# Writing the result in eight transfers as its tiles are finished, in a two-block network on one core

## The chip, the cores and the metric

One core of a Trainium2 chip runs the whole program in one launch. The metric is the device time of one execution in microseconds; the median of several runs is given. Everything below is float32 data; the matrix products are made of three products of a rounded high part and a low part each.

## The reference

Two blocks of two layers each run one after the other on a sequence of 512 positions with 1024 features. The first block has a short convolution mixer, an RWKV-7 mixer and two squared-ReLU MLPs under adaptive modulation; the second has a gated delta rule mixer, a stick-breaking attention with shared keys and values, and two SwiGLU layers. What matters here is the last step of the last layer: the SwiGLU's down projection is added to the residual stream, and the stream is the result.

```python
def swiglu(x, w_gu, w_down):
    g, u = jnp.split(x @ w_gu, 2, axis=-1)
    return (jax.nn.silu(g) * u) @ w_down

        # second_block, the end of each layer
        h = h + swiglu(rms_norm(h, ffn_norm[layer]), ffn_w_gu[layer], ffn_w_down[layer])
    return h
```

## The kernel before

The residual stream stands in on-chip memory as X, with 128 partitions, 8 tiles (KT) of 512 positions (T): tile m holds features 128 m to 128 m + 127 for all positions. X stays there from the load at the start to the store at the end. The result in main memory, `out`, has the same layout (128, 8, 512), so a partition's 8 tiles are 16 KB in a row, and one tile is 2 KB of each.

Weights come in chunks through three buffers ST on SP's queue (`sync_load`, L394), in the order that `order()` writes down. ScalarE makes the high part WH of a chunk (L403), VectorE the low part WL (L411), and TensorE multiplies (L680, L681 and L686 for high by high, high by low, low by high). A buffer of ST is loaded anew when the low part of the chunk before it in that buffer is made; WH and WL of chunk j are made when the products of chunk j - 3 are done.

The last stage is the second half of the last SwiGLU's down projection, tag `dn11`: eight chunks of 704 KB, one for each output tile m, with 11 contraction tiles of the gated values GH and GL. For each m TensorE sums 33 products into one accumulator, and VectorE adds it to X (L734 in `vector_residual`, the branch without a modulation column) and counts the step ("dn11", m) in the tally `res`. The order of the tiles is 0 to 7. Behind the last weight load in SP's program stand the wait for ("dn11", 7), the one store of X (L3076, with the semaphore s_out), and the wait for its landing; after that the engines meet and the program ends. Each engine runs its own program in order, and a wait stops all that stands behind it on that engine. On SP nothing stands behind the last weight load but this.

Of the kernel before, what the change touches and what calls it, by code (L numbers as in the profile page):

```python
# [14 lines left out]
KT = 8  # L15
# [213 lines left out]
def build(nc, x, cols, tab, w, lo2, out):  # L229
    ctx = ExitStack()  # L230
    with ctx:
        at = [SCRATCH + 128]

        def place(name, shape, dt, off=None):
            size = 4 * int(np.prod(shape[1:]))
            if off is None:
                off = at[0]
                at[0] += (size + 31) // 32 * 32
            return nc.alloc_sbuf_tensor_at(name, shape, dt, offset=off)

        X = place("X", [P, KT, T], F32)
# [48 lines left out]
        def semaphore(name):  # L290
            return ctx.enter_context(nc.semaphore(name))
# [4 lines left out]
        s_lo, s_g2, s_gt, s_out = semaphore("s_lo"), semaphore("s_g2"), semaphore("s_gt"), semaphore("s_out")  # L296
# [3 lines left out]
        def tally(name):  # L300
            tallies.append(Tally(semaphore(name)))
            return tallies[-1]
# [7 lines left out]
        norm_vec, out_vec, res = tally("norm_vector"), tally("out_vector"), tally("residual_added")  # L310
# [74 lines left out]
        def sync_load(e, pos):  # L385
            name, i = sched[pos]
            _, kt, c = STREAM[name]
            if pos >= 3:
                before, b = sched[pos - 3]
                if before == "ada":  # L390
                    e.wait_ge(*ada.at(b, 3))
                else:
                    e.wait_ge(*lo.at(number[before, b]))
            e.dma_start(ST[:, pos % 3, 0:kt * c], w[name][i]).then_inc(s_st[pos % 3], 16)  # L394
# [543 lines left out]
        def load_first(e, d, k):  # L938
            src = w["ada"].rearrange("(b h) p f -> b h p f", h=2)[0:4, k // 4, :, 512 * (k % 4):512 * (k % 4) + 512]
            src = src.rearrange("(c d) p f -> p c d f", d=2)[:, :, d, :]  # L940
            e.dma_start(halved(W0[:, k, :], d), src).then_inc(s_ad[d][k], 16)
# [2109 lines left out]
        def sync_program(e):  # L3051
            e.dma_start(CC[:, :], cols).then_inc(s_cols, 16)
            for k in range(4):
                load_first(e, 0, k)
            for pos in range(len(sched)):
                if sched[pos] == ("lwa", 0):
                    e.dma_start(LO2[:, :], lo2[:, 0, :]).then_inc(s_lo, 16)
                    e.dma_start(TB2[:, :], tab[:, NMAIN:NMAIN + 384]).then_inc(s_lo, 16)
                if sched[pos] == ("wo", 0):
                    e.wait_ge(*mm.at("v", 7))  # L3060
                    e.dma_start(LG2[:, :, :], lo2[:, 1:3, :]).then_inc(s_g2, 16)
                    e.wait_ge(*scan_mm.at("g", 7))
                if sched[pos] == ("wo", 1):
                    e.wait_ge(*scan_mm.at("y0", 7))
                    e.wait_ge(*scan_vec.at("mq", 7, 1))
                if sched[pos] == ("gin", 4):
                    e.wait_ge(*mm.at("down11", 7))
                    e.dma_start(TG2[:, :], tab[:, NMAIN:NTAB]).then_inc(s_gt, 16)
                if sched[pos] == ("so", 2):
                    e.wait_ge(*att_vec.at("low", 7))  # L3070
                sync_load(e, pos)
                if pos < 2:
                    for k in (range(4, 8), range(8))[pos]:
                        load_first(e, pos, k)
            e.wait_ge(*res.at("dn11", 7))
            e.dma_start(out, X[:, :, :]).then_inc(s_out, 16)  # L3076
            e.wait_ge(s_out, 16)

        for program in (tensor_program, scalar_program, vector_program, pool_program, sync_program):
            program(Dry())  # L3080
# [4 lines left out]
        @block.sync  # L3085
        def _(e):
            sync_program(Engine(e))
# [102 lines left out]
```

## Time and profile before

| | us |
|---|---|
| runs | 3031.82, 3033.35, 3038.51 |
| median | 3033.35 |
| span of the profiled execution, first to last instruction | 3027.8 |
| TensorE busy in it | 2896.0 (96%) |
| VectorE busy | 1602.0 (53%) |
| ScalarE busy | 1050.7 (35%) |

The time that lies around the span of the profiled execution is not in the trace; the median of the runs is 5.5 us above that span. The whole of main memory's traffic is 265.01 MB read and 2.10 MB written, and the 2.10 MB are the result. The times in the views are microseconds from the span's start. "PE" is TensorE, "DVE" VectorE, "ACT" ScalarE, "SPq" the queue of SyncE from which transfers are issued; "landing" is when a transfer's semaphore has its full count.

### The profile page before, as it was taken

The page shows a single profiled execution, that of the slowest core. Times are in us where ns is not written, and L with a number is a line of the kernel's source. Part 1 is how long each engine was busy: PE and PEld are TensorE (multiplying, and loading weights), DVE is VectorE, ACT ScalarE, POOL GpSimd, SP SyncE. Part 2 cuts the span into 40 slices and gives each one's busy share as a digit, 9 for nine tenths or more (in the row PEclk, how much of TensorE's full clock was granted, in tenths as well). Part 3 has the DMA queues.
Part 4 walks back from the last instruction along what each step waited for, and adds up shares of the span by engine and source line. Part 5 has one row for each costly group of instructions (what it writes and reads, how often), then busy time and mean ns, then how long its engine had stood idle before and what let it go on. Part 6 is the DMA issues. An engine that isn't in the chain of part 4 may idle for free.

```text
span 3027.8 us, 47939 instructions
## 1 busy us (share of the span) xinstructions
PE 2896.0 (96%) x21558; PEld 2342.8 (77%) x21558; DVE 1602.0 (53%) x2261; ACT 1050.7 (35%) x1351; POOL 176.1 (6%) x143
## 2 busy tenths in 40 slices
PE   6999999989999989999989999899999998999999
PEld 4887888768788877888766666678888786788887
DVE  6766555274477754323276666554344557554342
ACT  3225324253222224324243233242222447542221
POOL 0010000110222200000200000010000000000000
PEclk8999999999999999999999999899999999999999
DMA  6554545221000022222211111022322220222321
GB/s 245 208 185 150 195 179 182 102 72 54 16 3 4 4 99 84 98 97 98 94 56 43 43 43 43 15 89 89 108 93 81 98 84 1 84 95 71 120 80 66
DMA packets 41853, 270.19 MB, mean 89 GB/s; under 512 B 4400, under 2 KB 4656, under 8 KB 13488
## 3 DMA queue, kind: packets, MB, share of 16 engines
q1 hardware_dynamic: 41360, 264.54, 24.5%
q8 instruction: 169, 2.77, 0.4%
q10 hardware_dynamic: 288, 2.59, 0.2%
q14 instruction: 36, 0.29, 0.0%
HBM read 265.01 MB, written 2.10 MB: 88 GB/s over the span
## 4 chain that ended last, share of the span: by engine, by line
PE 86%; DVE 8%; ACT 4%; issue 1%; DMA 1%; POOL 0%; SPq 0%; DVEq 0%; ACTq 0%
PE ps L680 21%; PE ps L681 20%; PE ps L686 20%; PE ps L2167 6%; PE ps L2946 1%; PE ps L1710 1%; PE ps L1727 1%; PE ps L1721 1%; PE ps L2854 1%; DVE WL L411 1%; PE ps L2276 1%; PE ps L2333 1%; PE ps L478 1%; PE ps L2327 1%; PE ps L2302 1%
## 5 line engine op out<-in xcount | busy, mean ns | idle before, releaser
L680 PE MATMUL ps<-HH,WH 128*128 128x512 f32 x1928 | 767.9, 398 | 23.7 <-ACT HH L657 23.7
L681 PE MATMUL ps<-HH,WL 128*128 128x512 f32 x1928 | 756.6, 392 | 0.0
L686 PE MATMUL ps<-HL,WH 128*128 128x512 f32 x1928 | 731.3, 392 | 1.7 <-DVE HL L632 1.7
L411 DVE TENSOR_TENSOR WL<-ST,WH 128x2048 fp32r<-128x2048 f32 (+3 forms) x230 | 464.6, 2021 | 233.3 <-ACT WH L403 233.1
L403 ACT ACTIVATE WH<-ST 128x2048 fp32r<-128x2048 f32 (+1 forms) x211 | 383.5, 1817 | 320.6 <-PE ps L686 285.7
L680 PEld LDWEIGHTS ps<-HH,WH 128*128 128x128 f32 x1928 | 365.9, 190 | 107.6 <-issue 29.7
L686 PEld LDWEIGHTS ps<-HL,WH 128*128 128x128 f32 x1928 | 365.2, 189 | 81.3 <-DVE HL L632 4.5
L681 PEld LDWEIGHTS ps<-HH,WL 128*128 128x128 f32 x1928 | 366.4, 190 | 79.0 <-issue 3.8
L680 PE MATMUL ps<-GH,WH 128*128 128x512 f32 x928 | 361.7, 390 | 0.0
L681 PE MATMUL ps<-GH,WL 128*128 128x512 f32 x928 | 361.0, 389 | 0.0
L686 PE MATMUL ps<-GL,WH 128*128 128x512 f32 x928 | 359.8, 389 | 0.0
L686 PEld LDWEIGHTS ps<-GL,WH 128*128 128x128 f32 x928 | 174.2, 188 | 36.3
L681 PEld LDWEIGHTS ps<-GH,WL 128*128 128x128 f32 x928 | 174.2, 188 | 36.1
L680 PEld LDWEIGHTS ps<-GH,WH 128*128 128x128 f32 x928 | 174.2, 188 | 35.8
L731 DVE SCALAR_TENSOR_TENSOR X<-ps,MOD,X 128x512 f32<-128x512 f32 x48 | 35.8, 749 | 198.0 <-PE ps L686 198.0
L539 POOL TENSOR_TENSOR ACC<-ACC,TMP 128x512 f32<-128x512 f32 x43 | 57.4, 1334 | 1326.6 <-ACT TMP L528 1326.3
L976 DVE TENSOR_TENSOR GL<-TMP,GH 128x512 fp32r<-128x512 f32 x64 | 44.3, 692 | 169.2 <-ACT GH L969 169.2
L2167 PE MATMUL ps<-HH,WH 128*128 128x512 f32 x256 | 118.8, 464 | 2.9 <-ACT UU L2183 2.9
L467 DVE SCALAR_TENSOR_TENSOR ADA<-ST,SM,ADA 128x512 f32<-128x512 f32 x140 | 107.9, 771 | 4.3
L2167 PE MATMUL ps<-HL,WH 128*128 128x512 f32 x256 | 102.8, 402 | 0.0
L2167 PE MATMUL ps<-HH,WL 128*128 128x512 f32 x256 | 102.6, 401 | 0.0
L734 DVE TENSOR_TENSOR X<-X,ps 128x512 f32<-128x512 f32 x48 | 32.6, 685 | 129.6 <-PE ps L686 129.6
(382 smaller groups left out, 3560.0 us busy)
## 6 DMA issues: line engine op xcount, KB each, us to landing
ST<-w_m SPq DMA_DIRECT2D x64, 1024.0 KB, 4.9
ST<-w_gu SPq DMA_DIRECT2D x44, 1024.0 KB, 4.8
ST<-w_ada SPq DMA_DIRECT2D x40, 1024.0 KB, 6.3
ST<-w_dn SPq DMA_DIRECT2D x32, 704.0 KB, 4.0
ST<-w_gin SPq DMA_DIRECT2D x16, 1024.0 KB, 4.8
ST<-w_cin SPq DMA_DIRECT2D x12, 1024.0 KB, 5.1
ST<-w_rkv SPq DMA_DIRECT2D x12, 1024.0 KB, 4.7
W<-w_ada SPq DMA_DIRECT2D x16, 512.0 KB, 13.1
```

The lines of the kernel that those rows point to most:

```text
L403: e.activation(WH[:, j % 3, 0:n], ST[:, pos % 3, 0:n], ACT.Copy).then_inc(*hi.up(j))
L411: o = e.tensor_tensor(WL[:, j % 3, cut], ST[:, pos % 3, cut], WH[:, j % 3, cut].bitcast(F32), ALU.subtract)
L467: e.scalar_tensor_tensor(out=ADA[:, d, :], in0=tile[:, q, :], scalar=cc, in1=ADA[:, d, :], op0=ALU.mult, op1=ALU.add).then_inc(*ada.up(n, q))
L478: o = e.matmul(ps[:, q:q + 1], acc[:, 128 * q:128 * q + 128], tb("ones")[:, 0:1], start=True, stop=True)
L539: e.tensor_tensor(sums_of(t)[:, :], sums_of(t)[:, :], tmp.tile(("square", t, k)), ALU.add).then_inc(*sumsq.up(t, k))
L680: e.matmul(ps[:, :], wh[:, k, cs], H[:, k, :], start=(k == 0), stop=False)
L681: e.matmul(ps[:, :], wl[:, k, cs], H[:, k, :], start=False, stop=False)
L686: o = e.matmul(ps[:, :], wh[:, k, cs], L[:, k, :], start=False, stop=(k == kt - 1))
L731: e.scalar_tensor_tensor(out=X[:, m, :], in0=ps[:, :], scalar=gcol(m), in1=X[:, m, :], op0=ALU.mult, op1=ALU.add).then_inc(*res.up(tag, m))
L734: e.tensor_tensor(X[:, m, :], X[:, m, :], ps[:, :], ALU.add).then_inc(*res.up(tag, m))
L976: e.tensor_tensor(GL[:, m, :], tmp.tile((tag, m)), GH[:, m, :].bitcast(F32), ALU.subtract).then_inc(*out_vec.up(tag, m))
L2167: o = e.matmul(ps[:, :], a[:, k, c0:c0 + P], b[:, k, :], start=(k == 0 and part == 0), stop=(k == KT - 1 and part == 2))
```

## The change

SP's program behind the last weight load. Instead of one wait for the last residual addition and one store of all of X, there are eight waits, one for each tile's addition, with a store of that tile behind each; the last wait is for the landing of all eight. The tile's store reads 2 KB of each partition and writes 2 KB rows, 16 KB apart, in `out`.

```diff
@@ -3072,9 +3072,10 @@
                 if pos < 2:
                     for k in (range(4, 8), range(8))[pos]:
                         load_first(e, pos, k)
-            e.wait_ge(*res.at("dn11", 7))
-            e.dma_start(out, X[:, :, :]).then_inc(s_out, 16)
-            e.wait_ge(s_out, 16)
+            for m in range(KT):
+                e.wait_ge(*res.at("dn11", m))
+                e.dma_start(out[:, m, :], X[:, m, :]).then_inc(s_out, 16)
+            e.wait_ge(s_out, 16 * KT)
```

## Rows read from the trace of the kernel before

**Rows 1.** The page: its head and the engines' busy time.

```profile
span 3027.8 us, 47939 instructions
PE 2896.0 (96%) x21558; PEld 2342.8 (77%) x21558; DVE 1602.0 (53%) x2261; ACT 1050.7 (35%) x1351; POOL 176.1 (6%) x143
```

**Rows 2.** The chain that ended last, its last pieces: start, length, what.

```profile
3020.14 0.24 PE ps L686
...
3020.41 0.69 DVE X L734
```

**Rows 3.** The timeline: first, second and last addition (VectorE), and SP's store.

```profile
2968.05 0.69 DVE L734 TENSOR_TENSOR X<-X,ps 128x512 f32<-128x512 f32 x1 [3.13 <-PE ps L686]
2975.53 0.69 DVE L734 TENSOR_TENSOR X<-X,ps 128x512 f32<-128x512 f32 x1 [4.38 <-PE ps L686]
...
3020.41 0.69 DVE L734 TENSOR_TENSOR X<-X,ps 128x512 f32<-128x512 f32 x1 [6.79 <-PE ps L686]
3021.12 0.35 SPq L3076 DMA_DIRECT2D out<-X  x1
```

**Rows 4.** SP's waits from 2900 on: total, times, longest.

```profile
SPq L3076 <- DVE X L734: 42.1, 1, 42.1
SPq L231 <- DMA out<-X: 5.9, 1, 5.9
```

**Rows 5.** The list of DMA issues: count, KB each, median us to landing.

```profile
out<-X SPq DMA_DIRECT2D x1, 2048.0 KB, 6.3
...
TG<-tab SPq DMA_DIRECT2D x1, 256.0 KB, 2.6
...
TB<-tab SPq DMA_DIRECT2D x1, 192.0 KB, 5.9
```

**Rows 6.** Windows at the store's events; last columns: clock, DMA share, GB/s.

```profile
3021.12:3021.96 0.84, 0.00 (x0) 0.00 (x0) 0.00 (x0) 0.00 (x0) 0.00 (x0) 1.00 0.00 0
3021.96:3026.44 4.48, 0.00 (x0) 0.00 (x0) 0.00 (x0) 0.00 (x0) 0.00 (x0) 0.69 1.11 468
...
3027.06:3027.40 0.34, 0.00 (x0) 0.00 (x0) 0.00 (x0) 0.00 (x0) 0.00 (x0) 0.50 0.00 0
```

**Rows 7.** The last weight load: SP's timeline, and its landing time by line.

```profile
2978.66 0.33 SPq L394 DMA_DIRECT2D ST<-w_dn  x1
DMA to landing us min/median/max: 4.1/4.1/4.1
```

**Rows 8.** Windows by tile, first column PE busy (and matmuls), then as above.

```profile
2968.05:2975.53 7.48, 7.48 (x34) 6.19 (x33) 2.32 (x3) 1.38 (x1) 0.00 (x0) 1.00 0.35 113
2975.53:2983.01 7.48, 7.48 (x34) 6.19 (x33) 2.31 (x3) 1.38 (x1) 0.00 (x0) 1.00 0.30 96
2983.01:2990.49 7.48, 7.48 (x34) 6.19 (x33) 2.31 (x3) 1.38 (x1) 0.00 (x0) 1.00 0.00 0
2990.49:2997.97 7.48, 7.48 (x34) 6.19 (x33) 2.32 (x3) 1.38 (x1) 0.00 (x0) 1.00 0.01 2
```

**Rows 9.** ScalarE's timeline: the last weight chunk's high part.

```profile
2998.03 1.38 ACT L403 ACTIVATE WH<-ST 128x1408 fp32r<-128x1408 f32 x1 [6.10 <-PE ps L686]
```

**Rows 10.** Windows at the events of the 256 KB load TG.

```profile
1509.81:1510.76 0.95, 0.83 (x2) 0.00 (x0) 0.75 (x1) 0.16 (x1) 0.00 (x0) 1.00 0.00 0
1510.76:1512.00 1.24, 0.62 (x2) 0.30 (x2) 0.00 (x0) 1.22 (x3) 0.08 (x1) 1.00 0.73 211
1512.00:1512.40 0.40, 0.40 (x2) 0.00 (x0) 0.00 (x0) 0.40 (x1) 0.40 (x1) 1.00 0.00 0
```

**Rows 11.** SP's timeline around the 192 KB load TB.

```profile
540.98 0.33 SPq L394 DMA_DIRECT2D ST<-w_m  x1
541.35 0.43 SPq L3057 DMA_DIRECT2D LO<-lo  x1
541.83 0.43 SPq L3058 DMA_DIRECT2D TB<-tab  x1
```

## The prediction

> **What bounds the kernel now.** I read the views from the whole to the end of the run. First the page's head and its busy shares: TensorE is busy for 96% of the span, no other compute engine for more than 53% [rows 1]. So a change in transfers can gain only where TensorE has already stopped, or where it waits for data; the diff touches only what SyncE (SP) does behind the last weight load, which points to the end.
>
> Then the chain of waits there. It runs through TensorE without a break up to 3020.38, through one VectorE addition of 0.69 us, and stops at its end, 3021.10 [rows 2]. The span ends at 3027.8 [rows 1]. The reader is to see that the last 6.7 us hold no work of a compute engine: this tail is all that the change can shorten.
>
> What fills it is one line of SP's timeline and two of its waits: the store of the whole result is issued at 3021.12, 0.02 us after the addition; SP had waited for it for 42.1 us, and then waits 5.9 us more for its landing [rows 3, 4]. The list of issues gives 2048 KB and 6.3 us from issue to landing [rows 5].
>
> The windows cut at the store's own events show its parts. A packet is put down at its start in that view. Nothing starts for 0.84 us after the issue; all 2.1 MB start within the next 4.48 us, at a DMA share of 1.11, so that an engine is busy for 4.48 x 1.11 = 4.97 us; and there is nothing any more for 0.34 us before SP goes on at 3027.40 [rows 6]. With 0.84 us ahead of the move and 0.34 us behind, the move itself is 6.28 - 0.84 - 0.34 = 5.10 us, of which 4.97 is busy time.
>
> **The change, part by part.** *Removed:* the wait for the last addition alone, and the 2048 KB store behind it. *Added:* eight waits on SP, each for one residual addition, and eight stores of 256 KB, 128 rows of 2 KB each. *Moved:* seven eighths of the bytes, from behind the last addition to where their tiles are done. No compute engine waits for a store and none gets a new instruction, and the tiles of X are written for the last time by these additions.
>
> *The first seven stores.* The additions come every 7.48 us, the first at 2968.05, the eighth at 3020.41 [rows 3] (eight rows; five in between follow the same step). SP can't turn to a store before it has issued its last weight load, at 2978.66 plus 0.33 us of issue [rows 7]. By then tiles 0 and 1 are done (2968.74 and 2976.22), so stores 0 and 1 go out back to back at about 2979.0 and 2979.4, and stores 2 to 6 at some 0.02 us behind their additions, 7.48 us apart. A store costs SP 0.35 us of issue [rows 3], seven cost 2.4 us, in time in which SP sits idle today (42.1 us of it). Queued behind SP's new waits are only the later stores; the last load stands ahead of all of them. I cost these seven at nothing. Two covers carry that. First, the DMA engines stand nearly empty in all five tile times from 2983.01 on (share 0.00 or 0.01; five rows, of which two stand), and TensorE works through a tile in 7.48 us, with 34 matmuls, where a weight load moves beside it (share 0.35 and 0.30) as where nothing does [rows 8]: transfers beside the matmuls don't slow TensorE. Were that cover gone, each per cent of 7 x 7.48 = 52 us would cost 0.5 us. Second, the last weight load shares the DMA engines with stores 0 and 1. It lands after 4.1 us, at 2982.8, and ScalarE reads it only at 2998.03, released by TensorE [rows 7, 9]: 15 us of slack. Two stores move 512 KB, at the big store's rate 5.10 / 4 = 1.3 us at most of delay.
>
> *The eighth store.* It is issued at 3021.12 as today, with nothing of the other seven in front of it, since the seventh went out 7.48 us earlier. Its landing time is the one unknown that matters. The part that doesn't hang on size is 0.84 + 0.34 = 1.18 us. The bytes are an eighth: 5.10 / 8 = 0.64 us, if rows of 2 KB move like rows of 16 KB. Sum 1.82 us. From the other side, the nearest row of the same shape is a load, 256 KB in 128 rows of 2 KB, alone on the queue: 2.6 us [rows 5]; its windows show 0.95 us to its first packet, 1.24 us of packets at a share of 0.73, and 0.4 us after [rows 10]. The difference is that its engines stood idle for a quarter of the move; their busy time, 1.24 x 0.73 = 0.91 us, is above the 0.64 us of the big store too. Ends: 1.8 us and 2.6 us. I take 2.0 us, nearer to the store, since it has the same direction, the same issuer and the same memory as the new one, plus 0.2 us for the smaller rows. Below the lower end lies only a move of no length, 1.2 us.
>
> The Trainium skill has a price for the same thing (DMA: Bandwidth & Descriptors, section Anatomy of one DMA): some 2.0 us fixed plus the bytes at 436 GB/s, stated for transfers that GpSimd issues. My estimate from it is 2.6 us for 256 KB and 6.8 us for 2 MB, so a gain of 4.2 us; the trace has 6.3 us for the second, with 1.2 us where the page has 2.0.
>
> *The sum.* 6.28 - 2.0 = 4.28 us off the tail, which goes from 6.7 to 2.4 us; what is late next is TensorE's last matmul, which nothing here moves. The profiled span becomes 3027.8 - 4.3 = 3023.5 us. The median of the runs shown is 3033.35, 5.5 us above that span; I take the difference as work around the span that stays. Predicted: 3033.35 - 4.3 = 3029.0 us, 0.14% less. With the bounds 2.6 and 1.2 us the gain is 3.7 to 5.1 us, so 3028.3 to 3029.7.
>
> About 0.2%, 6.07 us, is what a measurement of this kernel can tell from no change. The whole landing that the change can shorten is 6.28 us, so no size of the eighth store's cost makes this a clear gain: it is real, but within the bound.
>
> **The rivals.**
>
> (A) The forecast: the tail shrinks by 3.7 to 5.1 us. For it: the tail is bytes for 5.1 of its 6.7 us. 3029.0 us.
>
> (B) The tail doesn't shrink with the bytes. A 192 KB load took 5.9 us to land [rows 5], nearly as long as the 2048 KB store. If the small store does that, the gain is 0.4 us: 3033.0 us. Against it: that load was issued right behind loads of 1024 and 512 KB (540.98 and 541.35, itself at 541.83) [rows 11] and waited its turn behind them; the eighth store has an empty queue. The same time comes out if something around the span hid the landing all along.
>
> (C) Slower: the stores' fixed parts come one after the other at the end. Eight times 1.18 us and 5.10 us of bytes are 14.5 us where 6.28 stand now: 8.3 us more, 3041.6 us, 0.27% slower. It decides if a store takes longer than the 7.48 us between tiles, so that the queue backs up, or if SP reaches its first store only at the end. Against it: the same shape landed in 2.6 us, and SP is free from 2979.0 on. The Trainium skill (DMA: Bandwidth & Descriptors, section Rules for kernel authors) advises to coalesce many small transfers into one large one, which would speak for this rival; by the rows it applies to transfers that something waits for, and here only one is waited for.
>
> (D) The change doesn't do what it says: the early stores disturb what they run beside, by more than they save. At 4.3 us this needs matmuls 8% longer over 52 us, or the last load more than 15 us late. The tile times with and without transfers are equal [rows 8]. Priced at the point of balance: 3033.4 us.
>
> **How the numbers follow.** A 0.86, B 0.09, C 0.03, D 0.02. The predicted time is A's. The shown runs of before lie between 3031.82 and 3038.51, a scatter as large as the gain. For the range I take the lowest run less A's largest gain, 3031.8 - 5.1 = 3026.7, at the lower end; above, it reaches past B's 3033.0 to D's 3033.4. What is left out is C and a high scatter of the median. Chances: to be faster by over 6.07 us, a gain of 4.3 us needs scatter of 1.8 us more on top of it, somewhat beyond the 1.5 us by which the lowest run lies under the median: 0.14. Slower by over 0.2% is C and a part of D: 0.04. Within 0.2%: 0.82.
>
> **What the profile of the changed kernel would show.** Eight issues of 256 KB by SP, two at about 2979.0 and 2979.4, the others 7.48 us apart, the last 0.02 us behind the last addition. The last landing some 2.0 us after its issue: under 2.6 A holds, near 6 it is B. The seven tile times still 7.48 us: longer ones are D. The last load still landing far ahead of 2998.03. A span near 3023.5 us. The prediction is wrong if the span falls and the time doesn't, which puts the end outside the span, or if the last store's landing holds time that no byte explains.

## The result, and the profile after

| | before, us | after, us |
|---|---|---|
| median of 12 runs each | 3032.59 | 3024.16 |
| lowest to highest | 3024.14 to 3038.76 | 3019.26 to 3028.72 |
| span of the profiled execution | 3027.8 | 3023.5 |

The ratio of the times is 0.9971, with a 95% interval of 0.9958 to 0.9984: faster by 0.29%, where 0.14% was forecast, and the median lies 2.5 us under the lower end of the stated range. The profiled span fell by 4.3 us, to the 3023.5 us that were forecast. That the two spans differ by just this is luck, as single executions of one kernel lie further apart than that (below); what can be read from a trace is its tail, behind the last addition. The question of the experiments is where the rest of the 8.4 us between the medians comes from.

The head of the page of the kernel after, beside [rows 1]:

```profile
span 3023.5 us, 47946 instructions
PE 2897.5 (96%) x21558; PEld 2345.2 (78%) x21558; DVE 1601.5 (53%) x2261; ACT 1050.6 (35%) x1351; POOL 176.1 (6%) x143
```

Seven instructions more, the same busy times; what is shorter is no engine's work. The timeline of the kernel after, beside [rows 3]: the last load and the first stores, the last addition and the last store.

```profile
2978.61 0.33 SPq L394 DMA_DIRECT2D ST<-w_dn  x1
2978.98 5.03 SPq L3077 DMA_DIRECT2D out<-X  x3
...
3020.36 0.69 DVE L734 TENSOR_TENSOR X<-X,ps 128x512 f32<-128x512 f32 x1 [6.79 <-PE ps L686]
3021.08 0.33 SPq L3077 DMA_DIRECT2D out<-X  x1
```

In this profiled execution the last addition starts within 0.05 us of where it did before; from its start to the span's end it was 7.4 us and is 3.1 us. This tail, unlike the span, is the same within 0.1 us in other executions. Head and last addition of one more execution of the kernel before (tail 7.3 us), and of one more of the kernel after (3.1 us):

```profile
span 3025.9 us, 47939 instructions
3018.56 0.69 DVE L734 TENSOR_TENSOR X<-X,ps 128x512 f32<-128x512 f32 x1 [6.79 <-PE ps L686]
```

```profile
span 3018.7 us, 47946 instructions
3015.61 0.69 DVE L734 TENSOR_TENSOR X<-X,ps 128x512 f32<-128x512 f32 x1 [6.79 <-PE ps L686]
```

The windows cut at the last store's events, beside [rows 6] (last columns: clock, DMA share, GB/s):

```profile
3021.08:3021.90 0.82, 0.00 (x0) 0.00 (x0) 0.00 (x0) 0.00 (x0) 0.00 (x0) 1.00 0.00 0
3021.90:3022.75 0.85, 0.00 (x0) 0.00 (x0) 0.00 (x0) 0.00 (x0) 0.00 (x0) 1.00 0.82 308
3022.75:3023.10 0.35, 0.00 (x0) 0.00 (x0) 0.00 (x0) 0.00 (x0) 0.00 (x0) 1.00 0.00 0
```

The parts ahead of the move and behind it are what they were, 0.82 and 0.35 us where 0.84 and 0.34 stood. The move is 0.85 us for 256 KB, with 0.85 x 0.82 = 0.70 us of it busy. SP's waits and the list of issues, beside [rows 4] and [rows 5]:

```profile
SPq L3077 <- DVE X L734: 39.4, 6, 7.1
SPq L231 <- DMA out<-X: 1.7, 1, 1.7
```

```profile
out<-X SPq DMA_DIRECT2D x8, 256.0 KB, 2.0
```

The wait for the landing is 1.7 us where it was 5.9. The windows by tile, beside [rows 8]; the cuts are 0.05 us off this execution's additions:

```profile
2975.53:2983.01 7.48, 7.48 (x35) 6.20 (x34) 2.31 (x3) 1.38 (x1) 0.00 (x0) 1.00 0.43 100
2983.01:2990.49 7.48, 7.48 (x35) 6.20 (x34) 2.31 (x3) 1.38 (x1) 0.00 (x0) 1.00 0.27 101
2990.49:2997.97 7.48, 7.48 (x35) 6.20 (x34) 2.31 (x3) 1.38 (x1) 0.00 (x0) 1.00 0.10 37
```

A store moves beside the matmuls now (share 0.27 and 0.10 in the last two rows, where 0.00 and 0.01 stood), and the clock, the busy time and the step of 7.48 us are the same. The last load did feel stores 0 and 1; by line and by ScalarE's timeline, beside [rows 7] and [rows 9] (the second row is that of the eight stores):

```profile
DMA to landing us min/median/max: 5.1/5.1/5.1
DMA to landing us min/median/max: 2.0/2.0/5.6
```

```profile
2997.98 1.38 ACT L403 ACTIVATE WH<-ST 128x1408 fp32r<-128x1408 f32 x1 [6.10 <-PE ps L686]
```

It lands 5.1 us after its issue where it took 4.1, at 2983.7, and is read 14 us later, when TensorE releases ScalarE as before. A store right behind that load takes up to 5.6 us to land where one on an empty queue takes 2.0, and nothing waits for it.

One reading tells where the other 4 us were not: every run's time is its span plus 1.74 to 1.89 us, in all 207 runs, of all kernels below, whose spans are listed. What lies around the span is thus 1.8 us, before and after the change. By that, the profiled execution of the kernel before was a run of about 3027.8 + 1.8 = 3029.6 us, 3 to 4 us quicker than the medians shown.

### The profile page after: what moved, and what is told of

The parts are those of the page before. It is cut to its first block, busy times and chain, and to the rows that moved or that the text cites. A ratio compares the mean times of both kernels' runs of the same rounds, so it can differ in the third digit from the quotient of the medians.

```text
span 3023.5 us, 47946 instructions
## 1 busy us (share of the span) xinstructions
PE 2897.5 (96%) x21558; PEld 2345.2 (78%) x21558; DVE 1601.5 (53%) x2261; ACT 1050.6 (35%) x1351; POOL 176.1 (6%) x143
## 4 chain that ended last, share of the span: by engine, by line
PE 86%; DVE 8%; ACT 4%; issue 1%; DMA 1%; POOL 0%; SPq 0%; DVEq 0%; ACTq 0%
PE ps L680 21%; PE ps L681 20%; PE ps L686 20%; PE ps L2167 6%; PE ps L2946 1%; PE ps L1727 1%; PE ps L1710 1%; PE ps L1721 1%; PE ps L2854 1%; DVE WL L411 1%; PE ps L2276 1%; PE ps L478 1%; PE ps L2333 1%; PE ps L2327 1%; PE ps L2302 1%
```

## The experiments

Two theories. Theory 1: the change is worth the 4.3 us in the tail and nothing else; the rest of the difference of the first medians is scatter between executions, which goes with how long TensorE's clock stands at its low level. Theory 2: some 4 us more come from somewhere else, ahead of the tail or by an effect that the trace's tail doesn't hold.

**The same kernels again.** No edit: the changed kernel three more times, the kernel before once as if it were a change.

> The changed kernel once more. Theory 1 (the change is worth the 4.3 us of the tail and nothing else; the rest of the 8.4 us between the medians is scatter, made by how long TensorE's clock is granted low in a run): ratio near 0.9986, and among its runs about 3 us more time for each 0.001 less of mean granted clock. Theory 2 (some 4 us more come from a place outside the tail): ratio near 0.9971 again, and lower times than the kernel before by some 8 us at the same mean clock.

> The kernel before, unchanged, measured as if it were a change. Both theories: a ratio of 1.000; it shows how wide the scatter is and which granted clock goes with which time. Theory 1: at the same mean granted clock its runs are 4.3 us longer than those of the changed kernel. Theory 2: some 8 us longer.

> The changed kernel a third time, for the size of the gain: two measurements gave 8 us and 2.5 us between the means. Theory 1 (4.3 us in the tail, the rest scatter from the granted clock): all its runs together, against all runs of the kernel before, give 4.3 us within their error of about 1 us. Theory 2 (some 8 us): 8 us.

> The changed kernel once more, beside the next one. Theory 1 (4.3 us): some 4 us under the kernel before, within an error of about 1.6 us for this measurement alone. Theory 2: 8 us.

| | ratio to the kernel before | 95% interval |
|---|---|---|
| after, the first measurement | 0.9971 | 0.9958 to 0.9984 |
| after, again | 0.9991 | 0.9978 to 1.0004 |
| after, third | 0.9991 | 0.9978 to 1.0004 |
| after, fourth | 0.9984 | 0.9973 to 0.9996 |
| before, measured as a change | 1.0008 | 0.9993 to 1.0022 |

By means the four differences are 8.1, 3.2, 2.5 and 4.8 us (the second against all 47 runs of the kernel before that stand beside it, of which the table's ratio takes 35). In the last row the kernel before differs from itself by 2.8 us, so a single row says little. All 48 runs of the changed kernel have a mean of 3026.9 us, all 110 runs of the kernel before beside them 3031.2 us: 4.25 us, with a standard error of 0.8 us from the two scatters, so 2.7 to 5.8 us and a ratio of 0.9986. That is theory 1; 8 us is outside. The first measurement is part of this sum, and it raised the question: the three repeats alone give 3.5 us with a standard error of 0.9, so 1.8 to 5.3 us, which holds the 4.3 of the tail and not 8. The first measurement's interval ends just short of 0.9986. Its twelve runs had a mean granted clock of 0.9808, all 48 had 0.9796.

The runs' mean granted clock tells where the scatter goes. Means of the runs with a clock that is listed (98 before, 48 after; three of the levels):

| mean granted clock | before: runs, us | after: runs, us |
|---|---|---|
| 0.982 | 6, 3024.8 | 8, 3020.6 |
| 0.980 | 22, 3029.1 | 10, 3026.7 |
| 0.977 | 14, 3036.5 | 9, 3032.8 |

Within one kernel 0.005 of clock go with 12 us, 2.3 to 2.5 us for each 0.001 (I had expected 3), so the first measurement's 0.0012 above the mean of the 48 go with some 2.8 us. Side by side the kernels differ by 4.2, 2.4 and 3.7 us, and by 3.3 us when one slope is laid through all the runs, not by 8. This comparison comes out low: in the idle tail of the kernel before the clock stands at 0.69 on average, over 6.7 us in which no engine computes, and in that of the profiled kernel after at 1.00. That lowers the mean clock of the kernel before by 0.0007 and costs it no time. By the slope it hides some 1.6 us, an estimate. The tail of before in one window, clock third from the end:

```profile
3021.12:3027.78 6.66, 0.00 (x0) 0.00 (x0) 0.00 (x0) 0.00 (x0) 0.00 (x0) 0.69 0.74 315
```

The profiled executions show the scatter inside a run. Windows of the kernel before and after in the gated delta rule's stretch and behind it (PE busy and matmuls first; clock third from the end):

```profile
1560.00:1620.00 60.00, 57.16 (x528) 40.84 (x528) 39.17 (x82) 20.88 (x30) 4.03 (x4) 1.00 0.15 54
...
1960.00:2040.00 80.00, 77.78 (x358) 60.76 (x359) 43.88 (x57) 30.61 (x35) 7.77 (x6) 1.00 0.23 80
```

```profile
1560.00:1620.00 60.00, 57.22 (x488) 41.00 (x489) 36.61 (x76) 20.18 (x29) 3.29 (x3) 0.94 0.15 54
...
1960.00:2040.00 80.00, 77.78 (x359) 60.74 (x360) 43.92 (x57) 30.60 (x35) 7.80 (x6) 1.00 0.23 80
```

The same instructions of VectorE, of the kernel before and of the kernel after:

```profile
1559.43 1.54 DVE L2449 SCALAR_TENSOR_TENSOR v<-UU,CC,v 128x512 f32<-128x512 f32 x2
...
1609.50 0.15 DVE L2463 TENSOR_SCALAR GC<-ps 128x4 f32<-128x4 f32 x1
...
2038.90 2.29 DVE L411 TENSOR_TENSOR WL<-ST,WH 128x2048 fp32r<-128x2048 f32 x1 [1.11 <-ACT WH L403]
```

```profile
1561.76 1.54 DVE L2449 SCALAR_TENSOR_TENSOR v<-UU,CC,v 128x512 f32<-128x512 f32 x2
...
1614.93 0.15 DVE L2463 TENSOR_SCALAR GC<-ps 128x4 f32<-128x4 f32 x1
...
2038.85 2.29 DVE L411 TENSOR_TENSOR WL<-ST,WH 128x2048 fp32r<-128x2048 f32 x1 [1.11 <-ACT WH L403]
```

The mean clock of 0.94 is that of a clock at its low level (0.50) for 12% of these 60 us, 7 us, where the kernel before had 1.00 throughout. The kernel after was 2.3 us behind at the start (L2449) and 5.4 us behind at L2463, and TensorE got through 488 matmuls where 528 went through; by 2038.9 the kernel before had lost as much elsewhere, and the two are level. No code differs in all of this. So in a single stretch two executions drift apart by 3.1 us, not much less than the gain. Clock and time go together over the runs listed (the correlation is -0.95 in either kernel); no run here set the clock by hand, and why it falls in one execution and not in the next is open.

**More tail on purpose.** The kernel before stores the whole result a second time behind the first landing.

```diff
             e.wait_ge(s_out, 16)
+            e.dma_start(out, X[:, :, :]).then_inc(s_out, 16)
+            e.wait_ge(s_out, 32)
```

> The kernel before with its tail made longer on purpose: after the landing of the one store, the whole result is stored again. Theory 1 (a microsecond of tail is a microsecond of time): 6.3 us in the profile's tail and in the time, ratio 1.0021, and 10.5 us between this and the changed kernel. Theory 2 (a change of the tail moves the time by twice what the profile shows): 12 us, ratio 1.004.

The timeline of SP in it:

```profile
3019.85 0.35 SPq L3076 DMA_DIRECT2D out<-X  x1
3026.14 0.34 SPq L3078 DMA_DIRECT2D out<-X  x1
```

The second store is issued 6.29 us behind the first. The ratio is 1.0017 (1.0007 to 1.0028), by means 5.4 us with a standard error of 1.3 us, and 10.2 us to the changed kernel beside it (3038.3 and 3028.1 us). That fits a microsecond of time for a microsecond of tail; twice as much, 1.004, is outside the interval.

**The waits without the stores.** Eight waits, one store of the whole result behind them (the edit is shown against the changed kernel).

```diff
             for m in range(KT):
                 e.wait_ge(*res.at("dn11", m))
-                e.dma_start(out[:, m, :], X[:, m, :]).then_inc(s_out, 16)
-            e.wait_ge(s_out, 16 * KT)
+            e.dma_start(out, X[:, :, :]).then_inc(s_out, 16)
+            e.wait_ge(s_out, 16)
```

> The eight waits, but one store of the whole result behind the last of them. Theory 1: only the bytes left at the end count, so the tail is that of the kernel before (7.4 us from the end of the last matmul to the end of the span) and the ratio 1.000. Theory 2, in the form that SP's longer program or its waits change something before the tail: a gain of some 4 us, ratio 0.9986, with the tail unchanged.

1.0001 (0.9987 to 1.0015), and by its list of issues the landing of before:

```profile
out<-X SPq DMA_DIRECT2D x1, 2048.0 KB, 6.3
```

SP's waits and its longer program show no change by themselves; a gain of 4 us from them, 0.9986, was one form of theory 2 and lies just outside the interval.

**Two stores in place of eight.** Shown against the changed kernel.

```diff
-            for m in range(KT):
-                e.wait_ge(*res.at("dn11", m))
-                e.dma_start(out[:, m, :], X[:, m, :]).then_inc(s_out, 16)
-            e.wait_ge(s_out, 16 * KT)
+            e.wait_ge(*res.at("dn11", 6))
+            e.dma_start(out[:, 0:7, :], X[:, 0:7, :]).then_inc(s_out, 16)
+            e.wait_ge(*res.at("dn11", 7))
+            e.dma_start(out[:, 7, :], X[:, 7, :]).then_inc(s_out, 16)
+            e.wait_ge(s_out, 32)
```

> Two stores in place of eight: tiles 0 to 6 in one behind the seventh addition, tile 7 behind the eighth. Theory 1: only the store behind the last addition counts, so the profile's tail, from the end of the last matmul to the end of the span, is 3.1 us as with eight stores, and the gain is 4.3 us, ratio 0.9986. If the early start of the stores is what gives more than the tail, less than with eight: a ratio between 0.9986 and 1.000.

Its head and its list of issues; the last addition starts at 3017.45:

```profile
span 3020.6 us, 47940 instructions
```

```profile
out<-X SPq DMA_DIRECT2D x1, 1792.0 KB, 5.7
out<-X SPq DMA_DIRECT2D x1, 256.0 KB, 2.0
```

The end is the one of eight stores: 2.0 us of landing, 3.1 us from the start of the last addition. The ratio, 0.9993 (0.9979 to 1.0007), is too wide to tell 0.9986 from 1.000; the trace's tail does. Only the store behind the last addition counts for it.

**Eight stores, all at the end.**

```diff
+            e.wait_ge(*res.at("dn11", 7))
             for m in range(KT):
-                e.wait_ge(*res.at("dn11", m))
                 e.dma_start(out[:, m, :], X[:, m, :]).then_inc(s_out, 16)
```

> All eight stores of 256 KB, but issued only behind the last addition. If transfers in one queue overlap and the bytes set the time: 6.3 to 6.8 us from the first issue to the last landing, where the one store takes 6.3, so a tail of 7.4 to 8.0 us and a ratio of 1.000 to 1.0003. The rival of the prediction, that every store pays its fixed part by itself: 14.5 us, 8.3 us more than before, ratio 1.0027.

SP's timeline and its wait for the landing:

```profile
3015.53 4.47 SPq L3077 DMA_DIRECT2D out<-X  x8
```

```profile
SPq L231 <- DMA out<-X: 2.4, 1, 2.4
```

The eight issues take 4.47 us and SP goes on 2.4 us later: 6.9 us where the one store takes 6.3 and 6.3 to 6.8 was expected, ratio 1.0010 (0.9997 to 1.0023). The stores overlap; cutting the transfer costs 0.6 us when nothing hides it, and not the 8.3 us of rival C.

**What a landing is made of.** Two more kernels: one leaves four tiles for the end (against the kernel before), the other stores only 8 columns of the last tile and leaves the rest of it out of the result (against the changed kernel).

```diff
-            e.wait_ge(*res.at("dn11", 7))
-            e.dma_start(out, X[:, :, :]).then_inc(s_out, 16)
-            e.wait_ge(s_out, 16)
+            for m, ms in ((3, slice(0, 4)), (7, slice(4, 8))):
+                e.wait_ge(*res.at("dn11", m))
+                e.dma_start(out[:, ms, :], X[:, ms, :]).then_inc(s_out, 16)
+            e.wait_ge(s_out, 32)
```

> Two stores of 1024 KB, the first behind the fourth addition, the second at the end. If the landing is 1.2 us plus the bytes that are left at the rate of the large store (5.1 us for 2048 KB): 3.7 us from the last issue to the landing, a tail of 4.9 us.

```diff
-                e.dma_start(out[:, m, :], X[:, m, :]).then_inc(s_out, 16)
+                n = T if m < KT - 1 else 8
+                e.dma_start(out[:, m, 0:n], X[:, m, 0:n]).then_inc(s_out, 16)
```

> Of the eighth tile only 8 of 512 columns are stored (the rest of that tile's result is left out), so that its store has hardly any bytes. It measures the part of a landing that doesn't hang on size, which the prediction put at 1.18 us: 1.2 to 1.4 us from the last issue to the landing, where the whole tile took 2.0. If small stores to memory have a floor of their own: near 2.0 us.

Their lists of issues, the last store of each:

```profile
out<-X SPq DMA_DIRECT2D x1, 1024.0 KB, 3.8
```

```profile
out<-X SPq DMA_DIRECT2D x1, 4.0 KB, 1.4
```

4, 256, 1024 and 2048 KB land in 1.4, 2.0, 3.8 and 6.3 us (the first and the third from one execution each). From 256 KB to 2048 KB that is 4.3 us for 1792 KB, so 0.6 us for each 256 KB, and 1.4 us for everything else, which is what 4 KB still take. Of this 1.4 us, 0.82 + 0.35 = 1.2 us lie ahead of the move and behind it, as read from the changed kernel's windows; the 0.2 us left go with the 128 rows, tiny as they are here.

**A shorter end.** The last tile added and stored in two halves of 256 columns.

```diff
+                elif (tag, m) == ("dn11", 7):
+                    for part, cut in ((("dn11", "first half"), slice(0, T // 2)), (("dn11", 7), slice(T // 2, T))):
+                        e.tensor_tensor(X[:, m, cut], X[:, m, cut], ps[:, cut], ALU.add).then_inc(*res.up(*part))
...
-            for m in range(KT):
+            for m in range(KT - 1):
...
+            for part, cut in ((("dn11", "first half"), slice(0, T // 2)), (("dn11", 7), slice(T // 2, T))):
+                e.wait_ge(*res.at(*part))
+                e.dma_start(out[:, 7, cut], X[:, 7, cut]).then_inc(s_out, 16)
...
```

> As the changed kernel, but the last tile is added and stored in two halves of 256 columns, so that the first half's store leaves while the second half is added. If the end is one addition and one landing, whose parts are 0.69 us and 1.2 us fixed plus 0.8 us of bytes: the last landing some 0.3 us earlier, a tail of 2.8 us in place of 3.1, which is too little for the times to show, ratio as the changed kernel's, 0.9986. If the second store queues behind the first in SP's issue or on the DMA engines: no gain, 3.1 us.

Its head, the piece of its chain that is the first half's addition, and its list of issues:

```profile
span 3031.2 us, 47948 instructions
```

```profile
3028.15 0.42 DVE X L735
```

```profile
out<-X SPq DMA_DIRECT2D x2, 128.0 KB, 1.8
```

From the first half's addition to the end of the span it is 3031.2 - 3028.15 = 3.1 us, as in the changed kernel: the 0.3 us that I expected were not there. Half an addition takes 0.42 us and not half of 0.69, and the landing is shorter by 0.2 us at most. The ratio, 0.9984 (0.9971 to 0.9998), is the changed kernel's within its interval. No version here is quicker than the changed kernel by what a measurement can tell.

## Why the prediction was wrong, by its own steps

*The step that failed* is the base of the sum: "The median of the runs shown is 3033.35, 5.5 us above that span; I take the difference as work around the span that stays." What lies around the span is 1.8 us in every run. The other 3.7 us are the distance between two draws: the profiled execution was 1.6 us quicker than the mean of all 110 runs of the kernel before (3031.2 us), and the median of the three runs 2.2 us slower. On the mean of all those runs the same gain gives 3031.2 - 4.3 = 3026.9 us, which is the mean of all 48 runs of the changed kernel. So of the 4.8 us between the 3029.0 predicted and the 3024.16 measured, 2.1 us come from the base. The other 2.7 us lie in the twelve runs of that measurement, whose mean granted clock was 0.9808 where that of all 48 is 0.9796.

*The range* failed with it, as the scatter was sized too small: "I take the lowest run less A's largest gain" made the lowest of three runs, 3031.82, the floor of what the kernel before does. Its 110 runs go from 3022.72 to 3039.17 us. The four medians of the changed kernel, twelve runs each, are 3024.16, 3026.36, 3030.66 and 3028.27 us, 6.5 us apart; the prediction allowed 1.5 us for the fall of a median.

*Luck.* That the profiled span came to the forecast 3023.5 us shows nothing by itself: the four profiled executions of the changed kernel have spans of 3018.7 to 3027.4 us. Had I added 1.8 us in place of 5.5, the forecast would have been 3025.3 us, nearer to the 3024.16 measured, and 1.6 us below the mean of the 48 runs.

*Rival A* happened, and in the trace its gain holds. The end is one issue and one landing. The fixed part was put at 1.18 us and is 0.82 + 0.35 = 1.17 us. The bytes were put at 0.64 us plus 0.2 us for the smaller rows and took 0.85 us. Landing: 2.0 us forecast, 2.0 us measured. The 0.2 us was an allowance between two bounds, and that it came out so near has some luck in it. The load of the same shape (2.6 us) was the upper bound, and the store stayed well under it. The Trainium skill's price (DMA: Bandwidth & Descriptors, section Anatomy of one DMA), by which I estimated 2.6 us, was 0.6 us high for this store.

*The first seven stores* cost nothing, as stated: tile steps of 7.48 us with stores beside them. The delay of the last load was bounded at 1.3 us and was 1.0 us, with 14 us of slack left. Rival D is out by these rows. Rival B is out by the last store's landing of 2.0 us, and its other form, that something around the span hid the landing, by the 1.8 us around every span.

*Rival C* (8.3 us for eight fixed parts in a row) is out twice: SP was free at 2978.98, and when all eight stores are issued at the end they overlap and cost 0.6 us. The advice of the Trainium skill to coalesce (DMA: Bandwidth & Descriptors, section Rules for kernel authors) agrees in sign with that run. The changed kernel does the opposite and ends 4.3 us earlier, since seven of its stores run beside the matmuls and only the eighth is waited for.

*The chances:* within 0.2% was given 0.82. All runs together, 0.14% (0.09 to 0.19%, from 2.7 and 5.8 us of 3031.2), bear that out; the one measurement that followed the prediction gave 0.29%. The three repeats gave 0.09, 0.09 and 0.16%. The 0.14 for such a draw came from three runs; with runs between 3022.7 and 3039.2 us it was too small.

## What to carry to other kernels

Forecast the difference from the trace, and the level from many runs: a single profiled execution and a median of three may each lie off by as much as a good part of the change, and what lies between the profiled span and the time has to be read from runs that list both. A result that is complete piece by piece is best stored so that only a small piece is left at the end: what counts is the last store alone (here 1.4 us plus 0.6 us for each 256 KB), and two stores end as early as eight. A gain of one part in 700 is read from the trace's tail, cut at the last work before it, and not from one set of twelve runs.

## What the runs showed that was not expected

The same program's runs spread over 16 us (3022.72 to 3039.17), and that goes with the mean granted clock, some 2.3 us for each 0.001. SP's issues took longer one behind the other: eight in a row took 4.47 us, 0.56 us each, where single ones take 0.33 to 0.35. A store of 4 KB lands only 0.6 us sooner than one of 256 KB.
